# Two modulation sets in layer 1's attention, and waits per tile around the transposes of the gated sum

## The edit

The sets 4 and 5 (the last eight chunks) are computed in layer 1's attention, one chunk in each of the turns 1 to 8; layer 0's attention keeps the sets 1 to 3. Their loads, stores and the loads that read them move with them. The experts' use of the three slots is assigned anew. Around the transposes of `mix`, the barriers go; the transposes write banks 4 to 7 in place of 0 to 3 and wait for the sum of their own tile, and the low parts of the first two rows of weights are formed ahead of the last part of the sum.

```diff
+MOD_SETS = (tuple(range(1, MSETS + 1)), tuple(range(MSETS + 1, DEPTH * MSETS)))
...
+        ORDER = [([mod_block(0, c) for c in range(MCHUNKS)] if l == 0 else []) + list(B_IN) + [B_LORA]
+                 + [mod_block(g, c) for g in MOD_SETS[l] for c in range(MCHUNKS)] + list(range(4, BLOCKS))
+                 for l in range(DEPTH)]
...
-        pslot = [w_view(0), wide(z_flat[:, 0:4096]), wide(carve(9216, 4096)), w_view(1), w_view(2),
+        pslot = [w_view(2), wide(z_flat[:, 0:4096]), wide(carve(9216, 4096)), w_view(0), w_view(1),
...
-        PSLOT_OF_W = (0, 3, 4)
+        PSLOT_OF_W = (3, 4, 0)
...
-        def set_turn(n):
-
-            return 8 * (n // 5) + (1, 2, 4, 5, 7)[n % 5]
+        def set_turn(l, n):
+
+            return n + 1 if l else 8 * (n // 5) + (1, 2, 4, 5, 7)[n % 5]
...
-                    if l == 0 and done < MCHUNKS * (MSETS * DEPTH - 1) and v == set_turn(done):
-                        modulation(1 + done // MCHUNKS, done % MCHUNKS)
+                    if done < MCHUNKS * len(MOD_SETS[l]) and v == set_turn(l, done):
+                        modulation(MOD_SETS[l][done // MCHUNKS], done % MCHUNKS)
                         done += 1
...
-                barrier("pe", pe)
                 for n, i in enumerate(T):
+                    pe.wait_ge(*S.at("m", 3 * len(T) + n + 1))
                     if n >= 2:
                         pe.wait_ge(*S.at("sl", m_split(l, n - 2, 1) + 1))
                     for k in range(KD):
-                        ins = pe.transpose(bank[2 * (n % 2) + k // 4][:, (k % 4) * P:(k % 4 + 1) * P],
+                        ins = pe.transpose(bank[4 + 2 * (n % 2) + k // 4][:, (k % 4) * P:(k % 4 + 1) * P],
                                            mix[:, i, k * P:(k + 1) * P], ident)
                         if k % 4 == 3:
                             ins.then_inc(S["mt"], 1)
-                barrier("pe", pe)
+                pe.wait_ge(*S.at("sl", m_split(l, len(T) - 1, 1) + 1))
...
-                branch(*before)
-                barrier("dve", dve)
                 for k in range(2):
                     w_lo(S, l, out_ring, OUT_CHUNK + k, B_OUT[0], k)
+                branch(*before)
...
-                if l == 0:
-                    pool.wait_ge(s_mrow_sp, 64 * (MSETS * DEPTH - 1))
-                    load_gates(0, 0)
+                pool.wait_ge(s_mrow_sp, 64 * MOD_SETS[l][-1])
+                load_gates(l, 0)
```

More of the change, by code:

```diff
@@ L348, in mod_block, with blocks_in, layer_of, mods_in @@
             return MOD_B + g * MCHUNKS + c
[L350 to L353, removed]
+        ORDER = [([mod_block(0, c) for c in range(MCHUNKS)] if l == 0 else []) + list(B_IN) + [B_LORA]
+                 + [mod_block(g, c) for g in MOD_SETS[l] for c in range(MCHUNKS)] + list(range(4, BLOCKS))
+                 for l in range(DEPTH)]
+        def blocks_in(l, s):
+            return sum(at % 3 == s for at in range(len(ORDER[l])))
         def slot_of(l, b):
             at = ORDER[l].index(b)
-            return at % 3, FIRST[l] + at // 3 + 1
-        def mods_in(s, last):
-            return sum(b >= MOD_B and at % 3 == s for at, b in enumerate(ORDER[0][:last + 1]))
+            return at % 3, (blocks_in(0, at % 3) if l else 0) + at // 3 + 1
+        def layer_of(g):
+            return 0 if g <= MSETS else 1
+        def mods_in(l, s, last):
+            return (sum(b >= MOD_B and at % 3 == s for at, b in enumerate(ORDER[l][:last + 1]))
+                    + (mods_in(0, s, len(ORDER[0])) if l else 0))
         def mod_used(g, c):
-            at = ORDER[0].index(mod_block(g, c))
-            return w_used[at % 3], mods_in(at % 3, at)
+            l = layer_of(g)
+            at = ORDER[l].index(mod_block(g, c))
+            return w_used[at % 3], mods_in(l, at % 3, at)
         def mod_view(s):
@@ L468, in attention_pairs, with set_end @@
                     for g, (br, i) in enumerate(groups) for c in range(HEADS // 2)]
-        def set_turn(n):
-            return 8 * (n // 5) + (1, 2, 4, 5, 7)[n % 5]
-        def set_end(g):
-            return set_turn(MCHUNKS * g - 1) + 1
+        def set_turn(l, n):
+            return n + 1 if l else 8 * (n // 5) + (1, 2, 4, 5, 7)[n % 5]
+        def set_end(l, g):
+            return set_turn(l, MCHUNKS * (MOD_SETS[l].index(g) + 1) - 1) + 1
         def att_scale(br):
@@ L921, in wait_block_used @@
                 if prev >= MOD_B:
-                    sp.wait_ge(w_used[s], mods_in(s, at - 3))
+                    sp.wait_ge(w_used[s], mods_in(l, s, at - 3))
                 elif prev in B_IN:
@@ L938, in _ @@
                     s, n = slot_of(l, b)
[L939 to L943, removed]
+                    if at >= 3 and ORDER[l][at - 3] == mod_block(MOD_SETS[l][-1], MCHUNKS - 1):
+                        store_modulation(sp, MOD_SETS[l][-1])
+                    if at >= 5 and ORDER[l][at - 5] == mod_block(MOD_SETS[l][-1], MCHUNKS - 1):
+                        sp.wait_ge(s_mrow_sp, 64 * MOD_SETS[l][-1])
+                        turn_modulation(sp, l)
                     wait_block_used(l, at)
@@ L947, in _ @@
                         if g and c == MCHUNKS - 1:
-                            if g > 1:
+                            if g > MOD_SETS[l][0]:
                                 store_modulation(sp, g - 1)
@@ L975, in _ @@
                     expert_of = {}
-                for at, (w, t, half) in enumerate(LOADS[l]):
-                    s, n = expert_load(l, w, t, half)
+                for at, (name, t, half) in enumerate(LOADS[l]):
+                    s, n = expert_load(l, name, t, half)
                     r = unit(l, t)[half]
@@ L983, in _ @@
                     elif l and s in PSLOT_OF_W:
-                        wait_block_used(l, len(ORDER[l]) + PSLOT_OF_W.index(s))
+                        w = PSLOT_OF_W.index(s)
+                        wait_block_used(l, next(n for n in range(len(ORDER[l]), len(ORDER[l]) + 3) if n % 3 == w))
                     elif l and s == SLOTS - 2:
@@ L991, in _ @@
                     if l:
-                        rows = a[w][l, r].rearrange("(p k) n -> p k n", p=P)
+                        rows = a[name][l, r].rearrange("(p k) n -> p k n", p=P)
                     else:
-                        rows = a[w][l].rearrange("e (p k) n -> e p k n", p=P)[bass.ds(expert_of[r], 1)].rearrange(
+                        rows = a[name][l].rearrange("e (p k) n -> e p k n", p=P)[bass.ds(expert_of[r], 1)].rearrange(
                             "e p k n -> p (e k) n")
-                    dst = down_view(pslot[s]) if w == "w_expert_down" else pslot[s]
+                    dst = down_view(pslot[s]) if name == "w_expert_down" else pslot[s]
                     sp.dma_start(dst, rows).then_inc(p_full[s], 16)
@@ L1036, in modulation @@
             def modulation(g, c):
-                s, full = slot_of(0, mod_block(g, c))
+                s, full = slot_of(layer_of(g), mod_block(g, c))
                 pe.wait_ge(w_full[s], 16 * full)
@@ L1539, in _ @@
                             y_part(n)
-                barrier("act", act)
                 for k in range(2):
@@ L1545, in _ @@
                         part_hi(S, hT_rounded[:, 4 * c:4 * c + 4, i * P:(i + 1) * P],
-                                bank[2 * (n % 2) + c][:, :].rearrange("p (k t) -> p k t", k=4),
+                                bank[4 + 2 * (n % 2) + c][:, :].rearrange("p (k t) -> p k t", k=4),
                                 [S.at("mt", 2 * n + c + 1)])
-                barrier("act", act)
                 for half in range(2):
@@ L1878, in _ @@
                 for v in range(len(pairs) + 4):
-                    if l == 0:
-                        for g in range(1, MSETS * DEPTH):
-                            if v == set_end(g):
-                                modulated(g)
+                    for g in MOD_SETS[l]:
+                        if v == set_end(l, g):
+                            modulated(g)
                     if 1 <= v < len(pairs) + 1:
@@ L2068, in _ @@
                     inverse_root(S, NT, 1)
-                    load_gates(l, 0)
                 pool.wait_ge(*S.at("lorain", 64))
@@ L2118, in _ @@
                 ins.then_inc(S["wrs"], 1)
-                for _ in range(2):
-                    barrier("pool", pool)
                 inverse_root(S, len(T), 2)
```

## What the kernel has to compute

```python
for l in range(DEPTH):
    sh1, sc1, g1, sh2, sc2, g2 = split(silu(c) @ w_mod[l] + b_mod[l], 6)
    h = modulate(rmsnorm(x, norm_mix[l]), sh1, sc1)
    q, k, v, ..., g_a, g_b = split(h @ w_in[l])
    y_a, y_b = window_attention(...), latent_attention(...)
    mix = sigmoid(g_a) * (y_a @ w_o_a) + sigmoid(g_b) * (y_b @ w_o_b)
    x = x + g1 * (mix @ w_out)
    h = modulate(rmsnorm(x, norm_ffn[l]), sh2, sc2)
    x = x + g2 * grouped_moe(h, w_router, w_gate[l], w_up[l], w_down[l])
return rmsnorm(x, final_norm)
```

## Where the time went without the edit

| | us |
|---|---|
| median of 3 runs | 1461.74 |
| the runs | 1457.53 to 1461.81 |
| the profiled execution's own time | 1457.78 |
| its span | 1455.5 |
| TensorE matmul busy | 1133.3 (78%) |
| VectorE busy | 508.2 (35%) |
| ScalarE busy | 366.9 (25%) |
| GpSimd busy | 156.9 (11%) |

### One profiled run, no edit

How to read it: one execution, slowest core, us unless ns; L and a number is a source line. 1 busy time by engine, 2 the same in 40 slices (tenths; PEclk the granted TensorE clock), 3 DMA queues, 4 the chain that set the end, 5 groups by cost and what they waited for, 6 DMA issues and landing times. The chain is left out here.

```text
span 1455.5 us, 14551 instructions
## 1 busy us (share of the span) xinstructions
PE 1133.3 (78%) x5719; PEld 677.5 (47%) x5719; DVE 508.2 (35%) x1085; ACT 366.9 (25%) x781; POOL 156.9 (11%) x245
## 2 busy tenths in 40 slices
PE   3399889959997961999899916969698768878771
PEld 0186444538886851443433405745587623323320
DVE  0425655343334454211011145575455630000102
ACT  1233444433223220010001024445444200000001
POOL 2111122230000000010000020212200010000001
PEclk9599999979999975999999966999899869899995
DMA  9522477782311009899999961410156659999982
GB/s 336 185 76 81 183 295 301 262 295 72 116 59 58 0 29 393 355 419 416 427 428 428 374 219 38 152 59 1 58 179 249 228 194 426 426 428 427 427 364 102
DMA packets 66268, 347.98 MB, mean 239 GB/s; under 512 B 12992, under 2 KB 15056, under 8 KB 46736
## 3 DMA queue, kind: packets, MB, share of 16 engines
q1 hardware_dynamic: 54288, 300.42, 52.0%
q0 software_dynamic: 11616, 45.50, 8.2%
q10 hardware_dynamic: 288, 1.05, 0.2%
HBM read 332.70 MB, written 14.25 MB: 238 GB/s over the span
## 5 line engine op out<-in xcount | busy, mean ns | idle before, releaser
L1329 PE MATMUL bank<-wslot,arena 128*64 128x512 f32 (+1 forms) x672 | 270.6, 624 | 22.2 <-DMA hT<-in_w_expert_up 4.5
L1017 PE MATMUL bank<-rounded 128*128 128x512 f32 (+2 forms) x560 | 214.7, 383 | 37.4 <-DVE rounded L1647 33.8
L1018 PE MATMUL bank<-rounded 128*128 128x512 f32 (+2 forms) x560 | 213.1, 381 | 0.0
L1019 PE MATMUL bank<-rounded 128*128 128x512 f32 (+2 forms) x560 | 212.6, 380 | 0.0
L1329 PE MATMUL bank<-arena 128*64 128x512 f32 (+1 forms) x416 | 192.6, 619 | 10.8 <-DMA wslot<-in_w_expert_up 4.6
L1647 DVE TENSOR_TENSOR rounded<-wslot,rounded 128x512 fp32r<-128x512 f32 (+1 forms) x176 | 114.7, 660 | 203.3 <-ACT rounded L1391 203.3
L1391 ACT CAST rounded<-wslot 128x512 fp32r<-128x512 f32 (+1 forms) x176 | 103.8, 595 | 245.4 <-PE bank L1019 222.4
L1329 PEld LDWEIGHTS bank<-wslot,arena 128*64 128x64 f32 (+1 forms) x672 | 88.4, 153 | 131.9 <-issue 125.7
L1017 PEld LDWEIGHTS bank<-rounded 128*128 128x128 f32 x560 | 108.3, 193 | 60.2 <-POOLq L324 16.1
L1019 PEld LDWEIGHTS bank<-rounded 128*128 128x128 f32 x560 | 108.1, 193 | 20.0
L1018 PEld LDWEIGHTS bank<-rounded 128*128 128x128 f32 x560 | 108.4, 193 | 19.0
(11 more groups left out here) (238 smaller groups left out, 1234.4 us busy)
## 6 DMA issues: line engine op xcount, KB each, us to landing
wslot<-in_w_mod SPq DMA_DIRECT2D x24, 2048.0 KB, 8.5
wslot<-in_w_expert_gate SPq DMA_DIRECT2D x15, 2048.0 KB, 22.1
wslot<-in_w_expert_down SPq DMA_DIRECT2D x14, 2048.0 KB, 24.6
wslot<-in_w_expert_up SPq DMA_DIRECT2D x13, 2048.0 KB, 22.9
wslot<-in_w_in SPq DMA_DIRECT2D x12, 2048.0 KB, 8.8
arena<-in_w_expert_gate SPq DMA_DIRECT2D x9, 2048.0 KB, 24.0
arena<-in_w_expert_up SPq DMA_DIRECT2D x9, 2048.0 KB, 22.2
arena<-in_w_expert_down SPq DMA_DIRECT2D x8, 2048.0 KB, 24.0
```

The lines of the kernel that those rows point to most:

```text
L1017: pe.matmul(dst, hi(k, i), w_hi[:, 0:n], start=k == 0, stop=False)
L1018: pe.matmul(dst, lo(k, i), w_hi[:, 0:n], start=False, stop=False)
L1019: ins = pe.matmul(dst, hi(k, i), w_lo[:, 0:n], start=False, stop=k == kn - 1)
L1329: ins = pe.matmul(dst[rows, :], lhs[:, k, rows], rhs(w[half][0]), start=first, stop=last)
```

## Expected

The tensor engine was taken to set the pace in layer 0, and the chain through the other engines part of it in layer 1. The terms -14 + 11 - 3.7 = -6.7 us gave 1455 us, range 1448 to 1462.

## Measured

Faster: a run takes 1.2% less time than it did.

The changed kernel took 1441.64 us, the median of 6 runs (1440.05 to 1446.95), beside 1460.33 us for the kernel before (6 runs). The ratio is 0.988 with an interval of 0.9859 to 0.9901, so 14 to 21 us less, 18.7 us by the medians. The profiled execution spans 1438.4 us (1455.5 us before).

What follows compares the result with a forecast made beforehand.

Steps and rivals of the forecast that it cites:

- waits per tile: Around the transposes of the gated sum: shorter restarts in both layers, together 3.7 us saved, 1.7 us of it in layer 1.
- The eight chunks out of layer 0: Layer 0's attention: eight modulation chunks of 1.85 us leave the tensor engine, 14.8 us, of which 14 us counted as saved.
- The eight chunks in layer 1: First nine turns of layer 1's attention: chunks of 14.8 us return, some 4 us absorbed in waits, so 11 us cost.
- the wait of 3.64 us: Layer 1's attention: the tensor engine's wait for exponentials before one turn's transposes, which a chunk would fill only in part.
- the weights' low parts: Around the transposes of the gated sum: two low parts of the weights were to move behind the last product.
- The first projection loads: Layer 1's first projection loads wait for a later expert weight, claimed to lie well ahead of their use; no cost counted.

Runs made afterwards that it cites:

- second profile: Another execution of the unchanged changed kernel, on another chip than four of the follow-up runs; 1445.91 us, ratio 0.9917 to the kernel before.

## Afterwards

### Why the prediction was wrong

The forecast was 1455 us (1448 to 1462) and a gain of 6.7 us; the kernel took 1441.6 us, 18.7 us less. A second measurement of the same kernel gave 1445.9 us, 11.0 us less, and that too lies under the range. The direction was right, the size was not. The main cause of the gain is that layer 0's attention and the restart behind it became 17.7 us shorter (12.3 and 5.4 us), while the same work cost layer 1 only 6.8 us in its attention; the waits per tile add some 4 us.

- **The missing term: the wait between layer 0's attention and its gated products.** The forecast's sum has the eight chunks that leave layer 0, the same chunks in layer 1, and the waits per tile. The 15.9 us that TensorE waits behind layer 0's attention do not appear in it, so they were taken as fixed without a reason. They fell to 10.5 us (11.5 us in the second profile).
  - 4.6 of these 5.4 us were a GpSimd load that the barrier waited for. The last set was computed in the last turn, so its store ended at 309.2 us, GpSimd issued the gate load then, and the barrier behind it stayed shut until the load had landed: it opened at 315.3 us, with VectorE done at 310.6. With nothing changed in the old kernel but this load moved behind the barrier, TensorE's wait fell from 15.9 to 11.3 us and the time by about 5.4 us. With the load put back to the end of the attention in the changed kernel, where no store holds it up, the wait rose from 11.5 to 14.7 us and the time by 3.7 us. It could have been read ahead: the timeline of the kernel before names GpSimd's queue as what ScalarE waited for.
  - The other 0.8 us is VectorE's. From the opened barrier to the first product it was 9.8 us in the three profiles with the old loads and 8.9 us in the five with the new, as VectorE's low parts no longer run beside GpSimd's multiplications, which now come later. Behind layer 1's attention the same gave another 0.8 us. This is read from the traces; no run changed it alone.
- **The eight chunks out of layer 0: right, a little too large.** 14 us was forecast. Layer 0's attention took 149.4 to 150.9 us in three profiles with the sets in it and 136.4 to 138.9 us in five without; the first profiles of the two kernels have 12.3 us between them.
- **The eight chunks in layer 1: too dear for the first profile, nearly right for the others.** The forecast had 14.8 us of chunks, 4 of them absorbed in waits, so a cost of 11 us. In the first profile of the changed kernel the attention grew by 6.8 us, from 77.8 to 84.65; three more profiles with the sets in the same turns gave 87.5 us, a cost of 9.6 us. What differs is the granted clock, 0.98 against 0.94, and that the first profile had the high one is luck. The mechanism, chunks that fill TensorE's waits, holds: the first two chunks move nothing behind them, and with the chunks four turns later the attention took 90.4 us, with 2.6 us more of waits. Which waits would fill was not as expected: the wait of 3.64 us ahead of an early turn's transposes stayed at 3.42, while waits of 1.30, 0.54 and 1.13 us ahead of later transposes went.
- **The waits per tile: the mechanism right, the time of its own run not explained.** 3.7 us were forecast; the two restarts became 2.3 and 1.9 us shorter. The forecast put the weights' low parts behind the last product; in the trace VectorE forms them under the gated products, ahead of the last one. The old kernel with the waits per tile alone took 8.6 us less (5 to 10 us), twice what these stages show.
- **The first projection loads, forecast to lie well ahead of their use: true, and not the question.** With the experts' slots assigned anew, the first of layer 1's three projection loads waits for a later expert weight, and they now cross the last store of layer 0's expert results, on which the gathers wait. The timeline of the kernel before has the loads, the store and the first gather

```profile
812.41 23.69 SPq L955 DMA_DIRECT2D wslot<-in_w_in  x3
...
844.31 0.39 ACTq L1601 DMA_DIRECT2D y_rows<-arena  x1
...
851.82 0.98 POOL L2161 DMA_INDIRECT arena<-y_rows,row  x1 [15.16 <-PEq L324]
```

and the second profile of the changed kernel

```profile
818.62 7.41 SPq L964 DMA_DIRECT2D wslot<-in_w_in  x3
...
827.85 0.39 ACTq L1609 DMA_DIRECT2D y_rows<-arena  x1
...
837.65 0.98 POOL L2162 DMA_INDIRECT arena<-y_rows,row  x1 [17.46 <-PEq L325]
```

From store to gather it was 7.5, 7.7 and 8.3 us in the three profiles with the old slots and 9.65 to 9.8 us in the five with the new: 1.9 us given back. That the crossing loads are its reason is argued from the order in the traces (the store landed in 6.7 us where it had taken 4.4 in the kernel before) and was not tried by itself. The whole stretch from layer 0's output products to layer 1's first product was 377.6 to 378.3 us in the three and 378.3 to 381.9 us in the five.

The stages that the runs repeat give some 10.5 to 14.5 us (chunks out), 4.4 to 5.4 us (restart), 4 us (waits per tile), 0.8 us (layer 1's restart), less 6.8 to 9.7 us and 1.9 us: a gain between 8 and 16 us. The 11.0 us of the second measurement lie in it, the 18.7 us of the first above it. The first profile reached layer 0's attention 2.0 us earlier than the profile of before, in code that the change leaves alone but for its order of loads, at a mean granted clock of 0.89 in place of 0.86. The intervals of the two ratios, 0.9859 to 0.9901 and 0.9897 to 0.9937, just touch. What makes one series of runs 4 us faster than another stays open, beyond the clock in layer 1's attention (2.8 us between two profiles).

### What to carry to other kernels

Before work is taken off the end of a stage, look at what every engine still does between its last work and the barrier, GpSimd above all: in this kernel a load that GpSimd issued ahead of a barrier was part of the barrier until it had landed. Move such a load behind the barrier if its data is used later; here that alone was worth 4.6 us of wait. Work put into another stage costs less where its engine waits for others, but not each wait is filled, so count it wait by wait; and when buffers are dealt anew, ask not only whether a load is early enough for its user, but what it will cross on the way. Take a stage from more than one profile: the first profile of layer 1's attention was 2.8 us shorter than three others.

### What the runs showed of the hardware

- The barrier (a drain of each engine and a semaphore) opened 5.2 to 6.1 us after GpSimd had issued a load of 1024 KB, in each profile where nothing else came later: 309.26 to 315.31 in the kernel before, 297.64 to 302.86 with the load put back. The landings, 5.9 and 5.1 us after the issue, fit both: the barrier opened 0.12 and 0.13 us behind them. For this size the Trainium skill, in DMA: Bandwidth & Descriptors, Anatomy of one DMA — SWDGE (gpsimd) path, gives 2.0 us and the bytes over 436 GB/s, an estimate of 4.4 us. The measured landings are longer.
- VectorE's low parts, which read two SBUF operands, and GpSimd's multiplications are both slower side by side. In the old kernel with the gate load behind the barrier the first two low parts of 128x1024 took 1.23 and 1.22 us and the next two, beside GpSimd's multiplications, 1.43 and 1.42 us; in the changed kernel all four took 1.22 or 1.23 us. GpSimd's multiplications took 0.93 to 1.38 us beside them and 0.39 to 0.45 us where they come later in layer 0 of the changed kernel. The Trainium skill, in SBUF — State Buffer, SBUF: two separate sides, says that such a VectorE instruction and a GpSimd instruction that reads SBUF share one pair of ports, and that the second to come is held. The traces agree, with 0.2 us more on a low part of 1.2 us.
- TensorE's clock fell to its lower level during the transposes of layer 0 in both profiles of the changed kernel, but for different times: from 446.6 to 453.4 us in the first, so that the output products started at the lower level (450.32) and took 45.31 us, and from 449.2 to 452.6 us in the second, so that they started at the upper (453.75) and took 43.82 us.
